# Input transpositions taken from TensorE to VectorE by way of DRAM, and pointwise fills placed among the last attention steps

### Which function is being tuned?

```python
def mixer_layer(x, norm_g, w_in, w_dw, b_dw, ln_g, ln_b, w_pw, sink, w_out):
    h = rms_norm(x, norm_g)
    z = h @ w_in
    c_val, c_glu, c_gate, q, k, v, a_gate = jnp.split(z, split_points, axis=-1)
    q, k = apply_rope(q, pos), apply_rope(k, pos)
    conv_out = conformer_conv(c_val, c_glu, w_dw, b_dw, ln_g, ln_b, w_pw) * jax.nn.silu(c_gate)
    attn_out = banded_sink_attention(q, k, v, sink) * jax.nn.silu(a_gate)
    return x + jnp.concatenate([conv_out, attn_out], axis=-1) @ w_out
```

### What does the change do?

Twenty-four of the 34 fronts (numbers 10 to 33) no longer pass through TensorE. ScalarE scales such a block two steps ahead of its use and writes it in a permuted column order; the block is stored to DRAM, loaded back in four DMAs into the layout that VectorE's 32 x 32 transposition wants, and transposed by VectorE straight into `hT`. The gain is multiplied in afterwards, in place, one instruction per 128 channels. The fronts move to other steps (1, 2, 3 and 5 of a tile). In the last tile of the second wave the convolution's groups come two to a step, with four gate products after them, and the first tile's convolution result goes to its LayerNorm buffer in two parts. The first tile's statistics and normalisation start three steps sooner. Four of its eight pointwise products go into the attention wave's last four steps, where no Q is left; the other four follow, and the last three attention steps stand between the first output products.

The core of the diff, with the functions that it adds:

```diff
     if j == 0:
         return {1: [4, 5], 2: [6], 4: [7], 6: [8], 8: [9]}.get(s, [])
-    if j < NT - 1 and s in (2, 4, 6, 8):
-        return [6 + 4 * j + s // 2 - 1]
+    if j < NT - 1 and s in (1, 2, 3, 5):
+        return [6 + 4 * j + (1, 2, 3, 5).index(s)]
     return []
...
+def scaled_fronts(j, s):
+
+
+    i = W0_ORDER.index((j, s)) + 2
+    far = fronts(*W0_ORDER[i]) if i < len(W0_ORDER) else []
+    return [n for n in next_fronts(j, s) if n < 10] + [n for n in far if n >= 10]
...
+def ht_ready(j):
+
+    return (8, 20)[j] if j < 2 else 20 + 16 * (j - 1)
...
-STAT_STEP = 6
+STAT_STEP = 3
...
-LN0_FIRST = 9
-TAIL_PW = {1: 68, 3: 69, 5: 70, 7: 71}
-TAIL_OUT = {0: 72}
+LN0_FIRST = 6
+TAIL_PW = {5: 68, 7: 69}
+TAIL_OUT = {0: 70, 1: 71, 2: 72}
+
+
+def early_pw(t):
+
+    return t - 64 if t >= 64 else None
...
+def wave1_order(j):
+
+    if j < NT - 1:
+        return [(kind, i) for i in range(8) for kind in ("cg", "cv")]
+    o = []
+    for i in range(4):
+        o.extend([("cg", i), ("cv", 2 * i), ("cv", 2 * i + 1)])
+    return o + [("cg", i) for i in range(4, 8)]
...
+            def store_xn(n):
+                e.wait_ge(xn_done, n + 1)
+                if n >= 14:
+                    e.wait_ge(xt_in[n % 2], 64 * ((n - 14) // 2 + 1))
+                e.dma_start(out=xn_d[n % 4, :, :], in_=xn[n % 2][:, :]).then_inc(xn_out[n % 2], 16)
+
+            def load_xt(n):
+                e.wait_ge(xn_out[n % 2], 16 * ((n - 10) // 2 + 1))
+                if n < 12:
+                    e.wait_ge(pe_unit, unit_value[("vgh", 7)])
+                else:
+                    e.wait_ge(xtr_done, n - 11)
+                for a in range(4):
+                    e.dma_start(out=xt[n % 2][32 * a:32 * a + 32, :].rearrange("i (t c) -> i t c", t=4),
+                                in_=xn_d[n % 4, :, 512 * a:512 * a + 512].rearrange("(t i) c -> i t c", i=32)).then_inc(xt_in[n % 2], 16)
...
                 for n in next_fronts(j, s):
-                    load_x(n + 2)
+                    if n >= 10:
+                        load_xt(n)
+                if (j >= 1 and s == 8 or (j, s) == (0, 9)) and j + 1 < NT:
+                    store_ht(j + 1)
...
-                if fronts(j, s) and (fronts(j, s)[-1] - 5) % 4 == 0 and fronts(j, s)[-1] > 5:
-                    store_ht(front_home(fronts(j, s)[-1])[0])
+                for n in scaled_fronts(j, s):
+                    if n >= 10:
+                        store_xn(n)
+                    load_x(n + 2)
...
+                if j == NT - 1:
+                    e.wait_ge(hc_out, 16 * 7)
+                    e.wait_ge(pe_unit, unit_value[("cg", NT - 1, 5)])
+                    e.dma_start(out=hcp[:, 0:7, :], in_=hc_d[0, :, 0:7, :]).then_inc(hcp_in, 16)
+                    e.wait_ge(trb_done, 4 * j + 1)
+                    e.dma_start(out=hcp[:, 7, :], in_=hcs[:, 0:512]).then_inc(hcp7_in, 16)
+                    store_hc(j)
...
+                if t == 64:
+                    load_hc(1)
+                    load_r(0)
...
+                    if j == 0 and f in TAIL_OUT:
+                        mix_of_step(TAIL_OUT[f])
...
+                    pointwise(0, early_pw(t))
...
+                o, i = xn[n % 2][:, :], xb[:, :]
+                if n >= 10:
+                    o, i = o.rearrange("p (a b c) -> p b a c", a=4, c=32), i.rearrange("p (b a c) -> p b a c", a=4, c=32)
+                e.activation(out=o, in_=i, func=AF.Copy, scale=ssq[:, n % 8:n % 8 + 1]).then_inc(xn_done, 1)
...
+            def front_transpose(n):
+                j, b = front_home(n)
+                if b == 0:
+                    e.wait_ge(pe_unit, unit_value[("glu", j - 2, 7)])
+                    e.wait_ge(ht_out[j % 2], 16 * (j // 2))
+                e.wait_ge(xt_in[n % 2], 64 * ((n - 10) // 2 + 1))
+                e.transpose(out=hT[j % 2][:, :, b * 128:(b + 1) * 128].rearrange("p k (t i) -> p t k i", i=32),
+                            in_=xt[n % 2][:, :].rearrange("p (t k c) -> p t k c", t=4, c=32)).then_inc(xtr_done, 1)
+
+            def gain(j, half):
+
+                e.wait_ge(xtr_done, 4 * (j - 1))
+                for k in range(8 * half, 8 * half + 8):
+                    e.tensor_scalar(out=hT[j % 2][:, k, :], in0=hT[j % 2][:, k, :], scalar1=cv[:, G_N + k:G_N + k + 1], scalar2=None, op0=ALU.mult).then_inc(ht_done, 1)
...
+                elif t < 64 + AHEAD:
+                    pw_gate(0, early_pw(t))
...
                 for n in fronts(j, s):
-                    norm_gain(n)
+                    if n < 10:
+                        norm_gain(n)
+                    else:
+                        front_transpose(n)
+                if j >= 1 and s in (6, 7) and j + 1 < NT:
+                    gain(j + 1, s - 6)
```

More of the change, by code:

```diff
@@ L60, in front_home @@
     return (n - 6) // 4 + 1, (n - 6) % 4
-def fronts_before(j):
-    return 4 if j == 0 else 6 + 4 * j
+def ht_ready(j):
+    return (8, 20)[j] if j < 2 else 20 + 16 * (j - 1)
 LAG = 5
 AHEAD = 4
-STAT_STEP = 6
+STAT_STEP = 3
 def stat_pairs(t):
     return {STAT_STEP: ((0, 1), (2, 3)), STAT_STEP + 1: ((4, 5), (6, 7))}.get(t, ((), ()))
-LN0_FIRST = 9
-TAIL_PW = {1: 68, 3: 69, 5: 70, 7: 71}
-TAIL_OUT = {0: 72}
+LN0_FIRST = 6
[3 more added lines that the diff above has]
+    return t - 64 if t >= 64 else None
 def ln0_chunk(t):
@@ L139, in tensor_order @@
         for n in fronts(j, s):
-            front(n)
+            if n < 10:
+                front(n)
         if (j, s) == (0, 1):
@@ L143, in tensor_order @@
     for j in range(NT):
-        for oc in range(8):
-            o.extend([("cg", j, oc), ("cv", j, oc)])
+        o.extend([(kind, j, i) for kind, i in wave1_order(j)])
     for t in range(64 + AHEAD):
@@ L149, in tensor_order @@
             o.append(("q", t))
+        else:
+            o.append(("pw", 0, early_pw(t)))
         stats(0, a)
@@ L157, in tensor_order @@
             o.append(("release", 0))
-    for oc in range(8):
+    for oc in range(AHEAD, 8):
         o.append(("pw", 0, oc))
@@ L268, in build_nc @@
     v_d = nc.dram_tensor("v_d", [128, 34, 256], BF16).ap()
+    xn_d = nc.dram_tensor("xn_d", [4, 128, D], BF16).ap()
     hx_d = nc.dram_tensor("hx_d", [8, 128, NT, 544], BF16).ap()
@@ L311, in build_nc @@
         hTe = at("hTe", Z + 32768, [128, 16, 256], BF16)
+        xt = [at(f"xt{i}", Z + 32768 + 4096 * i, [128, D], BF16) for i in range(2)]
         khst = at("khst", Z + 40960, [128, 2, 256], BF16)
@@ L365, in build_nc @@
         xin_in = [sem(f"xin_in{i}") for i in range(4)]
+        xn_out = [sem(f"xn_out{i}") for i in range(2)]
+        xt_in = [sem(f"xt_in{i}") for i in range(2)]
         w_in_sem = [sem(f"w_in{i}") for i in range(RING)]
@@ L381, in build_nc @@
         hc_in = [sem(f"hc_in{i}") for i in range(2)]
-        hcp_in, hcp_out = sem("hcp_in"), sem("hcp_out")
+        hcp_in, hcp7_in, hcp_out = sem("hcp_in"), sem("hcp7_in"), sem("hcp_out")
         mixc_in = [sem(f"mixc_in{i}") for i in range(2)]
@@ L388, in build_nc @@
         pe_unit, stat_done = sem("pe_unit"), sem("stat_done")
-        dsq_done = sem("dsq_done")
+        dsq_done, xtr_done = sem("dsq_done"), sem("xtr_done")
         const_done, ms_done, ht_done, glu_done, tr_done = sem("const_done"), sem("ms_done"), sem("ht_done"), sem("glu_done"), sem("tr_done")
@@ L488, in store_ht @@
             def store_ht(j):
-                e.wait_ge(ht_done, 2 * fronts_before(j))
+                e.wait_ge(ht_done, ht_ready(j))
                 e.dma_start(out=ht_d[j, :, :], in_=hT[j % 2][:, :, :].rearrange("p k t -> p (k t)")).then_inc(ht_out[j % 2], 16)
@@ L661, in _ @@
                     load_win(0)
+                if j > 0:
+                    store_hc(j - 1)
                 e.wait_ge(cgate_done, 8 * j + 4)
                 e.dma_start(out=cg_d[j, :, 0:4, :], in_=cgs[:, 0:4, :]).then_inc(cg_out[0], 16)
-                if j > 0:
-                    store_hc(j - 1)
+                if j == NT - 1:
[5 more added lines that the diff above has]
+                    store_hc(j)
                 e.wait_ge(cgate_done, 8 * j + 8)
@@ L668, in _ @@
                 load_hx(j + 2)
-            store_hc(NT - 1)
             e.wait_ge(hc_out, 128)
-            e.wait_ge(pe_unit, unit_value[("cg", NT - 1, 7)])
-            e.dma_start(out=hcp[:, :, :], in_=hc_d[0, :, :, :]).then_inc(hcp_in, 16)
             load_win(1)
@@ L702, in _ @@
             load_mixm(0)
-            load_hc(1)
-            load_r(0)
-            for oc in range(8):
+            for oc in range(AHEAD, 8):
                 if oc in TAIL_PW:
@@ L717, in _ @@
                         load_r(n + 3)
-                    if j == 0 and f in TAIL_OUT:
-                        mix_of_step(TAIL_OUT[f])
                     if j == 0 and f == 1:
@@ L781, in _ @@
             for j, s in W0_ORDER:
-                for n in next_fronts(j, s):
+                for n in scaled_fronts(j, s):
                     rms_pow(n)
@@ L792, in _ @@
                     if s == 1:
```

(32 more changed lines are left out.)

### What did one profiled run look like?

The page is one execution under the profiler, slowest core; times in us unless marked ns, Lnnn a source line. Parts: engine busy times, 40 slices in busy tenths (PEclk is TensorE's granted clock), DMA queues, the critical chain, the costliest instruction groups (busy, mean ns, idle before and its releaser), DMA issues.

```text
span 2080.1 us, 33991 instructions; the slowest of 8 cores (2072.7 to 2080.1 us)
## 1 busy us (share of the span) xinstructions
PE 2014.6 (97%) x11168; PEld 1002.7 (48%) x11168; DVE 1273.8 (61%) x1798; ACT 984.0 (47%) x1856; POOL 143.9 (7%) x231
## 2 busy tenths in 40 slices
PE   4999999999999999998999999999899999999998
PEld 3554555455454555544444455555444444444443
DVE  4445545555544565567888878878664675566563
ACT  4332333333211111138998888888853454345331
POOL 1100000000051132000000000000000000000000
PEclk9999999999999999999999999999999999999999
DMA  9873333333296987750215121123844434533333
GB/s 227 197 198 121 98 128 118 105 115 126 81 179 172 242 212 197 184 178 15 83 52 147 37 86 53 60 72 94 183 175 159 182 143 162 183 145 153 148 129 135
DMA packets 63496, 284.54 MB, mean 137 GB/s; under 512 B 6240, under 2 KB 27744, under 8 KB 39136
## 3 DMA queue, kind: packets, MB, share of 16 engines
q1 hardware_dynamic: 57568, 244.62, 33.7%
q0 software_dynamic: 5760, 37.75, 10.8%
HBM read 230.18 MB, written 89.92 MB: 154 GB/s over the span
## 4 chain that ended last, share of the span: by engine, by line
PE 93%; DVE 3%; DMA 2%; issue 1%; ACT 1%; DVEq 0%; SPq 0%; POOLq 0%; ACTq 0%; POOL 0%
PE bank L849 54%; PE bank L950 21%; PE bank L937 5%; PE bank L858 3%; PE bank L896 2%; PE bank L904 2%; PE bank L886 2%; DMA ws<-wsl 1%; PE bank L841 1%; PE bank L877 1%; PE bank L876 1%; DVE mx L1316 1%; PE bank L924 1%; PE bank L925 1%; DMA hx_d<-S 1%
## 5 line engine op out<-in xcount | busy, mean ns | idle before, releaser
L849 PE MATMUL bank<-hT,ws 128*128 128x512 bf16 x5376 | 1202.9, 380 | 14.2 <-DVE ag L1295 7.8
L849 PEld LDWEIGHTS bank<-hT,ws 128*128 128x128 bf16 x5376 | 521.6, 98 | 623.4 <-issue 25.4
L1047 ACT ACTIVATE th<-bank 128x512 f32<-128x512 f32 x200 | 116.2, 581 | 589.2 <-PE bank L849 577.3
L950 PE MATMUL bank<-ws,mixC 128*128 128x512 bf16 x1024 | 241.9, 379 | 0.5 <-DVE mixC L1398 0.5
L950 PE MATMUL bank<-ws,mixM 128*128 128x512 bf16 x1024 | 241.9, 379 | 0.0
L1114 ACT ACTIVATE junk<-r 128x512 bf16<-128x512 f32 x128 | 79.9, 624 | 284.5 <-DVE r L1409 257.2
L1235 DVE SCALAR_TENSOR_TENSOR hst<-th,bank 128x512 bf16<-128x512 f32 x64 | 44.0, 688 | 255.4 <-ACT th L1047 255.4
L1409 DVE TENSOR_TENSOR r<-r,bank 128x512 f32<-128x512 f32 x128 | 86.9, 683 | 128.8 <-PE bank L950 127.9
L950 PEld LDWEIGHTS bank<-ws,mixC 128*128 128x128 bf16 x1024 | 100.1, 98 | 121.5 <-issue 1.0
L950 PEld LDWEIGHTS bank<-ws,mixM 128*128 128x128 bf16 x1024 | 100.2, 98 | 120.8
L1058 ACT ACTIVATE P<-sc,nm 128x385 bf16<-128x385 f32 x256 | 154.7, 609 | 4.1 <-DVE nm L1318 2.5
(11 more groups left out here) (107 smaller groups left out, 1858.2 us busy)
## 6 DMA issues: line engine op xcount, KB each, us to landing
xin<-xs SPq DMA_DIRECT2D x32, 1024.0 KB, 6.6
ws<-wsl POOLq DMA_DIRECT2D x32, 1024.0 KB, 13.7
hT<-ht_d SPq DMA_DIRECT2D x16, 2048.0 KB, 15.3
r<-xs SPq DMA_DIRECT2D x32, 1024.0 KB, 4.9
y<-r SPq DMA_DIRECT2D x32, 1024.0 KB, 3.8
ht_d<-hT SPq DMA_DIRECT2D x8, 2048.0 KB, 7.6
hx_d<-S SPq DMA_DIRECT2D x64, 136.0 KB, 3.1
hx<-hx_d SPq DMA_DIRECT2D x8, 1088.0 KB, 8.9
```

The lines of the kernel that those rows point to most:

```text
L849: ins = e.matmul(pb[:, 0:n], lhsT=w3[:, k, col:col + 128], rhs=src[:, k, t0:t0 + n], start=(k == 0), stop=(k == 15))
L950: ins = e.matmul(pb[:, :], lhsT=(mixC, mixM)[kh][j % 2][:, k, blk * 128:blk * 128 + 128], rhs=w8[:, k, :], start=(kh == 0 and k == 0), sto ...
L1047: e.activation(out=t[:, 0:n], in_=banks[bank_of[key]][:, c0:c0 + n], func=AF.Tanh, scale=0.5).then_inc(done, 1)
```

### What were the times without the change?

| what | value |
|---|---|
| time, median of 3 runs | 2083.11 us (2080.73 to 2084.41) |
| the profiled execution's own time | 2082.02 us |
| its span (first to last instruction, slowest core) | 2080.1 us |
| spans of the 8 cores | 2072.7 to 2080.1 us |
| TensorE (PE) busy | 2014.6 us, 97% of the span |
| VectorE (DVE) busy | 1273.8 us, 61% |
| ScalarE (ACT) busy | 984.0 us, 47% |
| chain that ended last | PE 93%, DVE 3%, DMA 2%, issue 1%, ACT 1% |

### What happened to the run time?

The kernel needs nearly the same time, 0.2% less.

The kernel with the change takes 2077.1 us (median of 9 runs, 2075.39 to 2079.45) against 2083.11 us. As a ratio that is put at 0.998 of the time before, 95% interval 0.9971 to 0.9988; the two medians alone give 0.997. It comes to 4 to 6 us where 30.6 were forecast.

A forecast was written before the change was run, and what follows sets the result against it. The prediction took TensorE to bound the kernel and summed 21.6 + 4 + 5 = 30.6 us off 2083.1, giving 2052.5 us. It predicted 2053 us, 2042 to 2070 us 8 times in 10, with slower at 0.08.

The forecast's parts named there:

- Transpositions, 21.6 us: Projections' tiles: 24 of 34 blocks go from TensorE to VectorE, at 0.90 us each, 21.6 us, all on the path.
- The strongest way to slower: VectorE waits for blocks from DRAM, or transposes at 4.6 ns a column, starving TensorE of PSUM banks; 48 us lost.
- The end of the attention wave, 5 us gained: Attention wave's end: four pointwise fills, 6.9 us of TensorE work, go where Q is missing; 5 of 7.9 us gained.
- The start of the attention wave, 4 us: Attention wave's start: earlier convolutions, statistics and normalisation give back about half of 8.6 us, 4 us.

### Why was the prediction wrong?

The forecast was 2052.5 us: 21.6 us from transpositions taken off TensorE, 4 us at the start of the attention wave, 5 us at its end. The measured time is 2077.1 us. The main cause is that what the change takes off TensorE was given back in places where it also moved work in the program order of engines that are not the bottleneck: 9.7 us in the first tile, and 6.0 us lost in place of 5 gained at the attention wave's end. With only ScalarE's order at that end turned round, the kernel took 2061.3 us; with only the loads of x in the first tile put back to their old place, 2065.4 us; with both, and the convolution's store at the start of the attention wave moved ahead of the loads there, 2051.6 us. That this last time is near the forecast is in part luck: the end of the wave then gained 7.4 us in place of 5, and its start, taken with the second wave, nothing in place of 4.

- **Transpositions, 21.6 us: right.** Twenty-four blocks at 0.90 us were to go, and the second to eighth tiles of the first wave went from 505.5 to 484.0 us, 21.5 less. VectorE was estimated at 51 us of a tile's 70; it is at 43.0, since a transposition takes 2.36 us and not 3.8, and a gain 0.36 us.
- **The strongest way to slower: half of it happened, and cost nothing there.** It was that VectorE waits for its blocks to come back from DRAM, or transposes at 4.6 ns a column. The second did not come: 2.36 us a block are 1.15 ns a column. VectorE does wait at the transpositions, 1.9 us a block and 45.1 us in all, but TensorE stays busy for all 70 us of a tile. A likely reason, which no run sets apart, is that the eight PSUM banks and VectorE's 27 us of a tile without work take it up. A loss of 2 us on an engine is not a loss of 2 us in the kernel.
- **No term for the first tile: the step that failed first.** The prediction began its sum with the 24 blocks and passed over what the edit does to the other ten, which stay on TensorE: their loads of x moved behind the step's stores and a table load on SyncE. They were issued only 1.3 us later but landed about 5 us later. ScalarE waited 15.3 us for x ahead of the eviction of V from PSUM (9.9 before), and TensorE 5.2 us for that eviction (0.3 before). Then TensorE waited 4.6 us for weights (0.4 before): GpSimd had issued their load 6.2 us later, and it took 16.2 us in place of 13.1, beside a store of hT that SyncE issued 12 us sooner than before. Around that wait the granted clock was half for 6.8 us, and the 32 matmuls behind it took 9.95 us in place of 7.07. With the loads of x put back alone, the second tile began at 130.0 us in place of 139.3. As that moved the store of hT back as well (from 106.9 to 120.0 us), it shows the order of SyncE's issues as the cause, and leaves open how much the store had in it.
- **The end of the attention wave, 5 us gained: wrong in sign.** The prediction counted TensorE's work for the four pointwise products (6.9 us) and one risk, that the attention result of the output product (mixM) is loaded too late. The risk was real but small, 2.4 us. What it did not follow was ScalarE's order: the last attention steps now stand between output products, and ScalarE executed the square of an output block ahead of the attention step that TensorE needs next. So the chain ran from TensorE's output product to VectorE's residual, ScalarE's square, its normalisation, and back to TensorE, which waited 3.8 and 3.4 us and then ran at half clock (10.2 us of it on the profiled core). With that one order turned round, the stretch from the wave's step 60 to the seventh output product fell from 118.5 to 104.9 us, 7.6 under the kernel before: the rearranged end was worth more than forecast.
- **The start of the attention wave, 4 us: not there (0.8 us slower, within the spread of the cores).** The prediction took the earlier convolution for an earlier LayerNorm input. The convolution is earlier, but VectorE may not write its result until the store of the one before has landed, and SyncE issues that store behind 3.8 MB of loads (hT, two tables, the K and V windows); it landed after 25.5 us, and VectorE waited 15.8. The Trainium skill (DMA: Bandwidth & Descriptors, Queues, rings and completion order) says that on each DMA engine the descriptors of one issuing engine are consumed in the order of its ring; the runs agree, since hT landed 14.1 us after its issue ahead of that store and 26.4 us after its issue behind it. With the store ahead of all loads VectorE waited 3.0 us but TensorE 5.4 us for hT; with it between hT and the tables the first 24 steps took 200.3 us against 206.8, so the term was there to be had, and was about 6 us. With only the LayerNorm statistics put back to their old steps, they took 204.7 us, so the earlier statistics account for about 2 us of this, and the store for the larger part.

That the start's 6 us turn into time rests on the stages of the trace, as only two times of that order count (2068.0 and 2069.1 us). With the loads of x put back TensorE still waits up to 2.5 us for weights in the first tile on some cores (up to 1.6 us before); why is open.

### What carries over to other kernels?

A forecast by the bottleneck engine's busy time tells what can be won, not what will be; for each instruction that the edit moves, look also at the queues of the other engines, and ask what now stands ahead of the result that the bottleneck needs next. Loads that feed the next step go ahead of stores and of loads with slack on the same queue, and an in-order engine that feeds the bottleneck must not have a wait for the bottleneck's own latest result ahead of that work. A stage ledger (the start of the first matmul of each stage, before and after) finds such losses, where whole-span busy shares (97% and 96% here) hide them.

### What did the runs show of the hardware?

In these traces VectorE's 32 x 32 transposition costs 1.15 ns a column (2364 ns for 2048) when it reads and writes runs of 32 bf16 elements, 1.9 ns (1920 ns for 1024) when it reads with a stride, and 4.6 ns (2380 ns for 512) when it writes single elements at a stride of 17. The Trainium skill (Vector Engine (DVE) Microarchitecture Reference, section 3.8, The reshape front-end and per-opcode configuration) has the transposition sustain one element per cycle per lane; the three forms of this trace differ by a factor of four, so that does not hold for all of them, and the measured cost is the one to count with.

A short wait of TensorE cost more than itself: 3.8 and 3.4 us of waiting in one stretch were followed by 6.8 and 3.4 us at half clock, which is about another 5 us. Not every wait did: behind the 2.4 us for mixM eight matmuls took 1.89 us, at full clock. Whole-span figures hardly show it; on the slowest core the mean granted clock went from 0.995 to 0.990.
